# Reordering the retention stage: where the state sums, the rotation, the gate columns and one weight split stand in their engines' streams

### What does this kernel compute?

```python
hc = modulate(rmsnorm_2(ctx, lp['norm_mix_g']), csh1, csc1)
kv_c = hc @ lp['w_in'][:, OFF_K:OFF_G]
kc = heads(kv_c[..., :QK_WIDTH], RET_DK) * k_scale
vc = heads(kv_c[..., QK_WIDTH:], RET_DV)
s_f, s_b = context_states(kc, vc, lg)          # einsum('hm,hmd,hme->hde', decay, kc, vc), twice
h = modulate(rmsnorm_2(x, lp['norm_mix_g']), sh1, sc1)
proj = h @ lp['w_in']
q = axial_rope(heads(proj[..., OFF_Q:OFF_K], RET_DK), row, col)
k = axial_rope(heads(proj[..., OFF_K:OFF_V], RET_DK), row, col) * k_scale
v = heads(proj[..., OFF_V:OFF_G], RET_DV)
y = bidir_retention(q, k, v, lg, s_f, s_b)
x = x + g1 * mix_tokens(proj, y, lp)           # pooling, gates, two output products, w_out
```

### Which lines change?

On TensorE, the state sums move from behind the sixth block (`unit(5)`) to behind the fifth, the transposes from behind the eighth block to behind the seventh, and the last block stands between the transposes and the scores. The four heads then run in one loop: two gate columns, the head's retention, the scores two heads ahead. ScalarE's list follows this: the copies of the states and the exponentials of the decay matrices stand ahead of the eviction of the sixth block, two splits stand at other places, and the split of tile 34 stands behind the evictions of the merged rows instead of ahead of them. On VectorE, the residual scaling moves to a place ahead of the key scaling, and the arguments of the decay matrices to a place ahead of the rotation. No instruction is added or taken away.

```diff
--- before.py
+++ after.py
@@ -1872,7 +1872,7 @@
                         last = self.mm(o, qd[:, s, h, t * P:(t + 1) * P], S[:, s, h, :], False, s == 1)
                 last.then_inc(y_.sem, 1)
 
-            for n in range(6):
+            for n in range(5):
                 unit(n)
                 if n == 0:
                     pe.wait_ge(*self.reduced.at(2))
@@ -1885,8 +1885,8 @@
                         last = self.mm(ps[4 + 2 * s + h // 2][:, (h % 2) * T:(h % 2 + 1) * T], kcw[:, s, h, t, :],
                                        vc[:, t, h * 256:(h + 1) * 256], t == 0, t == 1)
             last.then_inc(cs.sem, 1)
+            unit(5)
             unit(6)
-            unit(7)
             pe.wait_ge(*cse.at(4))
             pe.wait_ge(*roped.at(2))
             for n in range(2):
@@ -1895,21 +1895,15 @@
                         last = nc.tensor.transpose(ps[4 + 2 * n + h // 2][:, (h % 2) * T + t * P:(h % 2) * T + (t + 1) * P],
                                                    qkn[:, t, n * 512 + h * P:n * 512 + (h + 1) * P], self.ident)
                 last.then_inc(qkt.sem, 1)
-            column(0)
-            column(1)
+            unit(7)
             scores(0)
             scores(1)
-            column(2)
-            column(3)
-            retained(0)
-            scores(2)
-            column(4)
-            column(5)
-            retained(1)
-            scores(3)
-            for h in (2, 3):
-                column(4 + h)
+            for h in range(4):
+                column(2 * h)
+                column(2 * h + 1)
                 retained(h)
+                if h < 2:
+                    scores(h + 2)
             column(8)
             pe.wait_ge(*pt_.at(4))
             pe.wait_ge(*freed.at(2 * NU))
@@ -2006,50 +2000,39 @@
                 for h in range(4):
                     s_.activation(wfb[:, s, h, :], rcol[:, :, s], ACT.Exp, scale=lg[:, 4 * s + h:4 * s + h + 1]).then_inc(cw.sem, 1)
             evict(3)
-            high(8)
+            high(8, 9)
             act.wait_ge(*self.xlow.at(KD))
             act.wait_ge(*consts.at(48))
             for s in range(2):
                 for h in range(4):
                     s_.activation(qd[:, s, h, :], rows_[:, s, :], ACT.Exp, scale=lg[:, 4 * s + h:4 * s + h + 1]).then_inc(dec.sem, 1)
-            high(9)
             evict(4)
             high(10, 11)
-            evict(5)
-            high(12)
             act.wait_ge(*cs.at(1))
             for b in range(4):
                 s_.activation(S[:, b // 2, 2 * (b % 2):2 * (b % 2) + 2, :], ps[4 + b][:, :].rearrange("p (h e) -> p h e", h=2),
                               ACT.Copy).then_inc(cse.sem, 1)
-            high(13)
-            evict(6)
-            high(14)
             for h in range(4):
                 act.wait_ge(*dpre.at(h + 1))
                 o = Dm[:, h, :, :].rearrange("p m n -> p (m n)")
                 s_.activation(o, o, ACT.Exp).then_inc(dexp.sem, 1)
-            high(15)
-            evict(7)
-            high(16)
+            evict(5)
+            high(12, 13)
+            evict(6)
+            high(14)
             for n in range(2):
                 act.wait_ge(*qkt.at(n + 1))
                 for b in range(2):
                     s_.activation(qkT[:, 4 * n + 2 * b:4 * n + 2 * b + 2, :],
                                   ps[4 + 2 * n + b][:, :].rearrange("p (h t) -> p h t", h=2), ACT.Copy).then_inc(qke.sem, 1)
-            for h, tile in enumerate((17, 18)):
+            high(15)
+            evict(7)
+            high(16)
+            for h in range(4):
                 column(2 * h)
                 column(2 * h + 1)
-                high(tile)
-            retained(0)
-            column(4)
-            column(5)
-            high(19)
-            retained(1)
-            column(6)
-            retained(2)
-            column(7)
-            high(21)
-            retained(3)
+                high((17, 18, 19, 21)[h])
+                retained(h)
             column(8)
             act.wait_ge(*yvar.at(1))
             s_.activation(mv[:, :, 1], mv[:, :, 1], ACT.Sqrt).then_inc(yroot.sem, 1)
@@ -2086,12 +2069,12 @@
                 column(n)
                 if n % 2:
                     high(28 + (n - 17) // 2)
-            high(32, 33, 34)
+            high(32, 33)
             for b in range(KD // 2):
                 act.wait_ge(*merged.at(b + 1))
                 s_.activation(mgT[0][:, 2 * b:2 * b + 2, :], ps[b][:, :].rearrange("p (k t) -> p k t", k=2), ACT.Copy
                               ).then_inc(mhigh.sem, 1)
-            high(35, 36)
+            high(34, 35, 36)
 
         @self.block.vector
         def _(dve):
@@ -2127,6 +2110,10 @@
             dve.wait_ge(*lge.at(1))
             self.softplus_tail(link, y, mx, s1, s2, q_)
             v_.tensor_scalar(lg, q_, -1.0, None, ALU.mult).then_inc(lgr.sem, 1)
+            for k in range(KD):
+                v_.scalar_tensor_tensor(self.x[:, k, :], self.x[:, k, :], self.gains[:, 8, k:k + 1], self.R, ALU.mult, ALU.mult
+                                        ).then_inc(resid.sem, 1)
+            dve.wait_ge(*resid.at(KD))
             dve.wait_ge(*freed.at(2))
             dve.wait_ge(*cw.at(8))
             for s in range(2):
@@ -2134,6 +2121,12 @@
                     for t in range(TT):
                         v_.tensor_scalar(kcw[:, s, h, t, :], kc[:, t, h * P:(h + 1) * P], wfb[:, s, h, t:t + 1], None,
                                          ALU.mult).then_inc(kw.sem, 1)
+            dve.wait_ge(*consts.at(48))
+            dve.wait_ge(*cs.at(1))
+            for h in range(4):
+                o = Dm[:, h, :, :].rearrange("p m n -> p (m n)")
+                link(v_.tensor_scalar(o, rel[:, 0, :], lg[:, h:h + 1], None, ALU.mult))
+                v_.scalar_tensor_tensor(o, rel[:, 1, :], lg[:, 4 + h:5 + h], o, ALU.mult, ALU.add).then_inc(dpre.sem, 1)
             dve.wait_ge(*freed.at(12))
             qk5 = qkn.rearrange("p t (h s n) -> p t h s n", h=8, s=2)
             for t in range(TT):
@@ -2148,16 +2141,6 @@
                 if t == 0:
                     link(ins)
             ins.then_inc(roped.sem, 2)
-            dve.wait_ge(*consts.at(48))
-            dve.wait_ge(*cs.at(1))
-            for h in range(4):
-                o = Dm[:, h, :, :].rearrange("p m n -> p (m n)")
-                link(v_.tensor_scalar(o, rel[:, 0, :], lg[:, h:h + 1], None, ALU.mult))
-                v_.scalar_tensor_tensor(o, rel[:, 1, :], lg[:, 4 + h:5 + h], o, ALU.mult, ALU.add).then_inc(dpre.sem, 1)
-            for k in range(KD):
-                v_.scalar_tensor_tensor(self.x[:, k, :], self.x[:, k, :], self.gains[:, 8, k:k + 1], self.R, ALU.mult, ALU.mult
-                                        ).then_inc(resid.sem, 1)
-            dve.wait_ge(*resid.at(KD))
             dve.wait_ge(*dec.at(8))
             dve.wait_ge(*qke.at(2))
             for s in range(2):
```

### What did one profiled run look like?

The page is one execution under the profiler, slowest core; times in us unless marked ns, Lnnn a source line. Parts: engine busy times, 40 slices in busy tenths (PEclk is TensorE's granted clock), DMA queues, the critical chain, the costliest instruction groups (busy, mean ns, idle before and its releaser), DMA issues.

```text
span 2311.2 us, 39229 instructions
## 1 busy us (share of the span) xinstructions
PE 2179.4 (94%) x15830; PEld 2027.0 (88%) x15830; DVE 1003.9 (43%) x1894; ACT 1075.2 (47%) x1704; POOL 1626.5 (70%) x796
## 2 busy tenths in 40 slices
PE   8999885999999898899999999999999999999997
PEld 8998754999999896699988998898999999888886
DVE  3115633311311314431277312799999911222223
ACT  5434242534544424553455543255544455555554
POOL 6886403788788644578866574098766688999996
PEclk9999977999999988999999999999999999999999
DMA  7555546455555442155544253254433355655553
GB/s 276 187 193 188 219 182 231 175 195 183 187 195 182 155 183 73 58 202 199 182 163 163 107 202 130 81 166 158 143 128 128 132 170 183 203 195 195 191 193 136
DMA packets 76593, 393.56 MB, mean 170 GB/s; under 512 B 10525, under 2 KB 11549, under 8 KB 45729
## 3 DMA queue, kind: packets, MB, share of 16 engines
q1 hardware_dynamic: 76448, 391.58, 48.1%
HBM read 390.49 MB, written 1.05 MB: 169 GB/s over the span
## 4 chain that ended last, share of the span: by engine, by line
PE 69%; DVE 9%; issue 1%; POOL 1%; ACT 1%; DMA 1%; SPq 0%; POOLq 0%; DVEq 0%; PEldq 0%; ACTq 0%
PE bank L393 21%; PE bank L395 20%; PE bank L394 20%; PE bank L762 3%; PE bank L2376 2%; DVE peerR_eq L2623 1%; POOL ring_low L346 1%; DVE peerR_eq L2622 1%; DVE keep_xTlow L424 1%; DVE nsa_coef L1703 1%; PE bank L1481 1%; ACT ring_high L332 0%; PE bank L1495 0%; DVE peerR_i L2624 0%; POOL nsa_SB L1377 0%
## 5 line engine op out<-in xcount | busy, mean ns | idle before, releaser
L346 POOL TENSOR_TENSOR ring_low<-ring_raw,ring_high 128x2048 fp32r<-128x2048 f32 x199 | 921.0, 4643 | 427.2 <-ACT ring_high L332 426.8
L2337 POOL TENSOR_TENSOR peerS_low<-peerS_raw,peerS_high 128x512 fp32r<-128x512 f32 x512 | 671.4, 1328 | 178.8 <-ACT peerS_high L2463 177.4
L393 PE MATMUL bank<-keep_xThigh,ring_high 128*128 128x256 f32 x2016 | 572.9, 284 | 22.3 <-DVE keep_xTlow L424 9.2
L394 PE MATMUL bank<-keep_xTlow,ring_high 128*128 128x256 f32 x2016 | 566.6, 281 | 0.0
L395 PE MATMUL bank<-keep_xThigh,ring_low 128*128 128x256 f32 x2016 | 566.0, 281 | 0.0
L332 ACT ACTIVATE ring_high<-ring_raw 128x2048 fp32r<-128x2048 f32 x199 | 380.4, 1914 | 327.3 <-PE bank L395 283.9
L2463 ACT ACTIVATE peerS_high<-peerS_raw 128x512 fp32r<-128x512 f32 x512 | 320.8, 627 | 197.7 <-PE bank L395 182.1
L393 PEld LDWEIGHTS bank<-keep_xThigh,ring_high 128*128 128x128 f32 x2016 | 387.3, 192 | 28.2 <-POOL ring_low L346 13.4
L394 PEld LDWEIGHTS bank<-keep_xTlow,ring_high 128*128 128x128 f32 x2016 | 387.8, 192 | 0.4
L395 PEld LDWEIGHTS bank<-keep_xThigh,ring_low 128*128 128x128 f32 x2016 | 387.2, 192 | 0.0
L393 PE MATMUL bank<-keep_xThigh,peerS_high 128*128 128x256 f32 x1024 | 292.2, 285 | 14.7 <-issue 10.5
(11 more groups left out here) (463 smaller groups left out, 3728.8 us busy)
## 6 DMA issues: line engine op xcount, KB each, us to landing
ring_raw<-in_stream SPq DMA_DIRECT2D x238, 1024.0 KB, 4.8
peerS_raw<-in_experts SPq DMA_DIRECT2D x256, 512.0 KB, 3.6
start_x<-in_x SPq DMA_DIRECT2D x1, 1024.0 KB, 5.0
context_in<-in_ctx SPq DMA_DIRECT2D x1, 1024.0 KB, 7.3
mix_band_band<-in_band SPq DMA_DIRECT2D x1, 1024.0 KB, 7.6
peerT_keys<-in_stream SPq DMA_DIRECT2D x1, 1024.0 KB, 4.8
out<-keep_x SPq DMA_DIRECT2D x4, 256.0 KB, 2.1
mix_rel_rel<-in_ret SPq DMA_DIRECT2D x1, 512.0 KB, 3.5
```

Source lines behind the costliest of these rows:

```text
L346: self.nc.gpsimd.tensor_tensor(low_, self.raw_slot(n), high.bitcast(F32), ALU.subtract).then_inc(self.low_done.sem, 1)
L393: mm(out, sh, mh, start=start, stop=False)
L394: mm(out, sh, ml, start=False, stop=False)
L2337: g_.tensor_tensor(low[:, m % 2, cut], xraw[:, m % 3, cut], high[:, m % 2, cut].bitcast(F32), ALU.subtract).then_inc(made_low.sem, 1)
```

### How fast was the old version?

| | |
|---|---|
| median of 3 runs | 2314.01 us (2313.66 to 2316.54) |
| profiled execution | 2314.01 us, span 2311.2 us, granted clock 0.973 |
| busy: TensorE / VectorE / ScalarE / GpSimd | 2179.4 / 1003.9 / 1075.2 / 1626.5 us |
| TensorE busy in 1185 to 1232 us | 44.49 of 47 us |
| in 1232 to 1272 us | 39.98 of 40 us |
| in 1272 to 1316 us | 44.00 of 44 us |
| in 1331 to 1425 us | 92.33 of 94 us |
| granted clock in all four stretches | 1.00 |
| state sums begin / transposes begin | 1243.10 / 1272.00 us |

### Did it help?

The kernel now needs 1.0% more time.

The changed kernel takes 2337.95 us (median of 4 runs, 2336.1 to 2342.1) against 2315.28 us of the kernel before in the same comparison (4 runs, 2313.66 to 2317.51): a ratio of 1.0100, 95% interval 1.0083 to 1.0117, some 22.7 us slower. The profiled execution took 2335.02 us with a span of 2332.6 us.

The account below looks back on a forecast made before the run. TensorE was taken to bound the stage, with about 2 us of idle slivers to win at most. Terms of +6, +6.5 and +3.6 were summed to 16 us: 2314 + 16 = 2330 us, range 2319 to 2337.

Parts of the forecast that it names:

- The sums: State sums on TensorE: last key products wait for about three GpSimd splits; 7.4 us idle, less 1 us at block 5: +6.
- The rotation: Ahead of the transposes: 12 products, 7.8 us undisturbed, meet two splits with only block 6 to hide behind: +6.5 us.
- The split of tile 34: In the output product: the split, moved behind the last merged eviction, is ready at about 1411.2, wanted at 1407.6: +3.6 us.
- The retention in one loop: Retention, after the transposes: claimed to run with no new wait, so nothing was added to the time.

### Why was the prediction right in its direction and too low in its size?

The prediction was 2330 us, with 2319 to 2337 as the range; 2337.95 us were measured. The direction held, and so did the places of the three new waits of TensorE, two of them with their reasons; for the third the reason was too narrow. The forecast sum was 16 us. The mixing stage, from its first norm-sum product to that of the next stage, lost 24.2 us (241.0 before, 265.2 after).

**The main cause.** TensorE does the same work, but the state sums were moved to where their operands are not ready, and the rest of the chain behind them. With the sums alone put back behind the sixth block, and what hangs on them on the other engines, the stage fell by 17.28 of the 24.19 us, 15.3 of it where the sums, the transposes and their waits lie. With the split of weight tile 34 alone put back it fell by 5.99 us. The two were not tried together. With the sums put back, they still took 2.4 us more than before the change, with the residual scaling still ahead of the key scaling.

**The step that failed: a wait was priced at its idle time alone.** The prediction summed the idle microseconds of TensorE's new waits. They came out well: 7.4, 6.5 and 3.6 us were forecast, 6.33, 7.72 and 3.42 measured. That both sums are 17.5 is luck, as the misses of 1.1 and 1.2 us cancel. What it left out is that the granted clock fell from 1.00 to 0.50 in each wait and that TensorE took up its work at that clock: 1.79, 2.75 and 2.89 us by the trace, 7.43 in sum. With products that nothing reads put into the three waits, the granted clock stayed at 1.00 and the three stretches took 6.82 us less (the stage 7.66), so that is what the clock had cost. Without it the time would have been about 2331 us (an estimate: 2337.95 less 6.8), close to the forecast. The Trainium skill, "TensorE: Matmul & The Clock Gate", section "HAM oscillation — how this bites in real kernels", describes the same of a kernel that waits for its loads between groups of products: after each such wait the next group starts at the lower clock, every time anew. This trace agrees, with 5.26 us for the second half of the sums against 3.62 for the first.

**The sums: right.** It was forecast that the residual scaling (3.25 us), put ahead of the scaling of the context keys, pushes most of the 16 key products into GpSimd's splits of weight tiles, each of which lets one product by. They took 16.15 instead of 7.67 us, in a row of three splits, and the longest product 4.66 us against 0.28 in the median. With GpSimd held back until they were done, the same products at the same place took 3.23 us and the sums lost their wait. With the residual scaling alone moved away, the sums had no wait either and the stage fell by 9.92 us, though the key products still took 12.04: the change also lets ScalarE split tiles 8 and 9 one right behind the other, and in the trace the pause of 0.35 us that GpSimd had between them is gone. The Trainium skill, "SBUF — State Buffer", section "Who interferes with whom", names `tensor_scalar`, the operation of the key products, among those that can enter a mode in which VectorE takes the pair of ports that it shares with GpSimd, and states that whoever issues first then has the pair for the whole instruction while the other is blocked. The trace agrees: the longest of the products takes 4.66 us, about as long as a split (three in 13.60 us), and without a split beside them none takes over 0.29.

**The rotation: the place right, the reason too narrow.** The prediction said that the transposes would wait because one block instead of two stands between them and the rotation of queries and keys, and that two of the rotation's products meet splits. They did wait, 7.72 us, and two products met splits, so that the rotation took 16.3 us instead of the 7.7 that it needs alone. Its start is set by the block whose rows come last, and that block now stands behind the sums: from the rotation's start to the end of the one block left there are 8.8 us, where the forecast allowed about 10 (7.8 us and two products of 5.01 instead of 0.68 make 16.5, of which it left 6.5 uncovered). But the one block less is not the whole reason. With the second block put back between them, 5.54 us of the wait stayed, the first retention waited 2.69 us as well, and the stage was 1.42 us longer: the block released two more weight tiles, GpSimd split four in a row, and four of the rotation's products instead of two lasted 5 us. With the sums put back, and the transposes still a block early, there was no wait ahead of them: the sums stood behind that block again, and the rotation fell into a gap between splits. The wait in the sums has no part in it, as with that wait gone the transposes still waited 7.74 us. What had to come together were a rotation with only one block behind its start and the splits. Without the splits the rotation would have ended 82.9 us into the stage, and the block ahead of the transposes at 84.0, so just in time (an estimate: its start at 75.2 us plus the 7.7); this was not tried.

**The split of tile 34: right.** It came 3.42 us late (3.6 forecast); put back, no wait was left and the output product took 23.41 us as before, instead of 29.72.

**The retention in one loop: right.** No new wait was forecast there, and in the changed kernel TensorE is busy for 26.00 of the 26 us from 1290 to 1316 us and for 29.00 of the 29 from 1316 to 1345.

### What carries over to other kernels?

Where one engine is busy all the time, a reordering can win only its idle slivers (here 0.83 us) and can lose every cover that the old order gave; so ask of each moved step what had hidden its operands. Price a new wait of the matrix engine at its length and add what the products behind it lose at the lower clock: here 1.7 to 2.9 us for waits of 3.4 to 7.7, while one of 2.17 left the granted clock at 1.00. Work on VectorE like the scaling and the rotation here, which runs beside GpSimd's long splits, got through at one instruction for each split, so count the splits that stand in its way, not its own length, and expect that a block put in between brings splits of its own.

### What did the runs show that was not expected?

A wait of TensorE as short as 3.42 us cost nearly as much again in what followed (2.89 us; 1.7 in three other runs). One of 2.69 us lowered the granted clock too, and one of 2.17 did not. Giving the idle engine 37 products that nothing reads took 6.8 us off the stretches around its three waits. The same 16 products on VectorE took 3.23, 7.67, 12.04, 16.15 or 25.03 us in different orders of the other engines' work.
